# Interleaving one batch's second-table rows with the next batch's first-table rows in a gather-driven expert stage (one core)

## The chip, the cores and the metric

The kernel runs on one core of one Trainium2 chip. The metric is the device time of one execution in microseconds (us); lower is better.

## The reference, cut to what matters

Two layers of a hybrid decoder are applied to a prompt of 512 tokens and to 8 sample tokens. Each layer mixes tokens (window attention, a gated delta rule, stick-breaking attention), projects, and then runs a PEER feed-forward: for every token 8 heads choose 16 experts each out of 16384, so 128 experts per token. An expert is one row of 1024 floats in each of two tables, `u_tab` and `v_tab`:

```python
act = jax.nn.gelu(jnp.einsum('nd,ned->ne', xk, u_tab[ik]).astype(jnp.float32), approximate=False)
return jnp.einsum('ne,ned->nd', (gk * act).astype(v_tab.dtype), v_tab[ik])
```

All 128 dot products of a token must be known before its weights can go through GELU and before any of its `v` rows can be summed.

## The kernel before, in words

**Batches.** A batch is one tile of 128 prompt tokens (or the 8 samples, which take 16 gathers). Its first half, called "u", is 128 gathers: gather `n` fetches, for each of the 128 tokens (one per partition), the `u` row of its n-th expert, 128 rows of 4 KB, 512 KB in all. VectorE then takes the 128 dot products in one instruction (line 2539) and writes column `n` of `b.AV`. Its second half, called "v", is 128 gathers again, but each fetches the 128 expert rows of one token. TensorE sums them in groups of four tokens, here called quads (line 2626, `QUAD` = 32 quads of four): four 128x32 weights blocks `DR` by four gathered tiles, twice for the two halves of 512 columns, into the PSUM banks 6 and 7. Between the halves lie GELU (ScalarE), the multiplication by the gates (VectorE, at v row 1), a transpose (TensorE, at v row 2) and a copy (ScalarE, at v row 3), and ScalarE then fills the diagonals of `DR` quad by quad.

**The ring.** GpSimd issues every gather (line 2488) in the order of one list, `walked`, into a ring of `GR` = 12 tiles. Gather g waits until the user of gather g - 12 is done, by a count: `freed_by_dve` for a u row, `freed_by_pe` for a v row. A quad gives its four tiles back together. It stands in TensorE's program `LAG` = 2 steps behind its last row.

**Windows.** The program has four windows that hold prompt batches. In each, one unit (two tiles, a and b) goes through its experts, while the "prompt" lane computes the token mixers of the next unit; in the fourth the "sample" lane runs instead. `window` merges the programs by one plan of times from 0 to 1: the experts take 512 equal steps and 3 more (32 more where a sample batch is in it), the lane's stages have lengths of their own, and within a stage its ticks lie evenly. On each engine the instructions of all programs stand in the order of this plan, and each engine runs in order. At the end of a stage every engine counts `stage_over` up and then waits for all four (lines 2341 to 2357). By the lengths, the second and third quarter of a window hold the end of `heads`, `attend_a`, `attend_c`, `delta_chunks`, `delta_inverse` (32 ticks in a length of 64 out of about 606), `delta_scan`, `gated_norm`, `out_projection`, the second norm and the start of `queries`. `choose_tile`, which picks the experts, lies in the fourth quarter.

**Phases.** The list `walked` is made from phases. Before, each phase holds one half batch: u of a, v of a, u of b, v of b. Within a phase of two or more, rows would be taken in groups of four. `due` says at which step of the list a quad comes: two steps after its last row, whatever that step is.

**Where the tokens are read from.** The dots read the gathered tile in SBUF and the tokens `b.h`. From the ninth dot on (`FROM_PSUM` = 8) the tokens come from a PSUM copy `b.hp` if there is one. In the first three windows that copy lies in banks 6 and 7, which a v half needs for its sums, so

```python
elif last:
    b.hp = ps2[1 + b.part]
else:
    b.hp = ps2[3] if len(phase) == 1 else None
```

Of the kernel before, what the change touches and what calls it, by code (L numbers as in the profile page):

```python
# [35 lines left out]
GBLK = 512  # L36
# [123 lines left out]
GR = 12  # L160
NDG = 8
NDR = 4
LEAD = 4
LAG = 2
QUAD = P // 4
# [6 lines left out]
def build(nc, ins, outs):  # L172
    x_prompt, x_sample = ins["x_prompt"], ins["x_sample"]
    with ExitStack() as ctx:
        def sem(name):
            return ctx.enter_context(nc.semaphore(name))
# [4 lines left out]
        ps = [ps2[i // 2][:, (i % 2) * GBLK:(i % 2 + 1) * GBLK] for i in range(8)]  # L181
# [11 lines left out]
        gathered = [sem(f"gathered{i}") for i in range(GR)]  # L193
        freed_by_dve = sem("freed_by_dve")
        freed_by_pe = sem("freed_by_pe")
# [6 lines left out]
        diag_ready = sem("diag_ready")  # L202
# [41 lines left out]
        DR = AR.room(NDR, 4, QUAD)  # L244
# [4 lines left out]
        G_ = [AR.room(D) for _ in range(GR)]  # L249
# [16 lines left out]
        vec, act_, pe_, sp_, pool_ = nc.vector, nc.scalar, nc.tensor, nc.sync, nc.gpsimd  # L266
# [2136 lines left out]
        def paced(stage, length):  # L2403

            ticks, programs = stage
            return ticks, programs, length
# [18 lines left out]
        def experts(phases, last=False):  # L2425


            walked = []
            for phase in phases:
                rows = [(lo + (1 - lo) * (n // 4 + 1) / (b.n // 4), i, n, which, b) for i, (which, b, lo) in enumerate(phase) for n in range(b.n)]  # L2430
                walked += [(which, b, n) for _, _, n, which, b in sorted(rows, key=lambda row: row[:3])]
            batches = [b for phase in phases for which, b, _ in phase if which == "v"]
            for phase in phases:
                for which, b, _ in phase:
# [20 lines left out]
            for step, (which, b, n) in enumerate(walked):  # L2455
# [7 lines left out]
                    b.last_by_pe = Walked.by_pe  # L2463
                if which == "v" and n == b.n - 1:
                    b.flush_at = step + FLUSH_AFTER
            due = {}
            for step, (which, b, n) in enumerate(walked):
                if which == "v" and not b.sample and n % 4 == 3:
                    due.setdefault(step + LAG, []).append((b, n // 4))
            landed = lambda g: 16 * (g // GR + 1)  # L2470
            steps = len(walked) + FLUSH_AFTER
            at_step = lambda step: walked[step] if step < len(walked) else ("", None, None)
# [124 lines left out]
            def pe():  # L2597
                for step in range(steps):
                    which, b, t = at_step(step)
                    if which == "v" and b.sample:  # L2600
                        for n in range(t - LAG, b.n if t == b.n - 1 else t - LAG + 1):
                            if n < 0:
                                continue
                            g = b.of_row[n]
                            if n == 0 and b.turn > 0:
                                pe_.wait_ge(flushed, b.turn)
                            pe_.wait_ge(diag_ready, 1).then_inc(diag_ready, -1)
                            pe_.wait_ge(gathered[g % GR], landed(g))
                            for i in range(2):
                                last = pe_.matmul(ps[6 + i][0:b.rows, :], DG[n % NDG][0:b.parts, :], G_[g % GR][0:b.parts, i * GBLK:(i + 1) * GBLK],  # L2610
                                                  start=(n == 0), stop=(n == b.n - 1))
                            last.then_inc(freed_by_pe, 1)
                    if which == "v" and not b.sample:
                        if t == 2:
                            pe_.wait_ge(gated, 1).then_inc(gated, -1)
                            if b.turn > 0:
                                pe_.wait_ge(flushed, b.turn)
                            pe_.transpose(ps[6][:, 0:P], b.AV, ident).then_inc(weights_turned, 1)
                    for b, r in due.get(step, []):
                        pe_.wait_ge(diag_ready, 1).then_inc(diag_ready, -1)  # L2620
                        for j in range(4):
                            g = b.of_row[4 * r + j]
                            pe_.wait_ge(gathered[g % GR], landed(g))
                        for i in range(2):
                            for j in range(4):
                                last = pe_.matmul(ps[6 + i][j * QUAD:(j + 1) * QUAD, :], DR[:, r % NDR, j, :],  # L2626
                                                  G_[b.of_row[4 * r + j] % GR][:, i * GBLK:(i + 1) * GBLK], start=(r == 0), stop=(r == QUAD - 1))
                                if i == 1:
                                    last.then_inc(freed_by_pe, 1)
                    yield  # L2630

            return steps, {"pool": pool, "sp": sp, "dve": dve, "act": act, "pe": pe}
# [16 lines left out]
        def window(of_prompt, of_sample, phases, meanwhile=([], {})):  # L2649


            steps, programs = experts(phases, not of_prompt) if phases else (0, {})
            times = [(t, 0, "prompt") for t in when(of_prompt, 0.0, 1.0)] + [(t, 1, "sample") for stages, lo, hi in of_sample for t in when(stages, lo, hi)]
            times += [((n + 1) / steps, 2, "experts") for n in range(steps)]
# [39 lines left out]
        def tile_batch(u, i):  # L2694

            b = Batch(u.l, SLOTS, P, u.H[i], IDI[u.sets + i], u.IDT[i], GT[u.sets + i], ident, P, X[:, u.tiles[i], :], False)
            b.part = i
            b.y = outs["y_prompt"][0].rearrange("(t p) d -> p t d", p=P)[:, u.tiles[i], :]
            return b

        def sample_batch(l):

            return Batch(l, TOPK, SROWS, H2S[0:SROWS], IDI_S[0:SROWS], None, GT_S[0:SROWS], cst("gather8")[0:SROWS], NB, X[0:NB, NT, :], True)
# [23 lines left out]
               [([paced(LS.sample_norm(samples[0], rooms[0][0], m.HT), 8)], 0.0, 0.02), ([paced(rest, 50)], 0.02, 0.23), (rest_of_samples, 0.237, 1.0)], [], late)  # L2727
        for k, u in enumerate(units):
            a, b = (tile_batch(u, i) for i in range(2))
            phases = [[("u", a, 0.0)], [("v", a, 0.0)], [("u", b, 0.0)], [("v", b, 0.0)]]  # L2730
            if k == 0:
                s = sample_batch(0)
                phases = [[("u", s, 0.0)], [("v", s, 0.0)]] + phases
            if k < 3:
                own = None
                if k == 2:
                    own = Room()
                    own.u, own.m, own.normed = samples[1], rooms[1][0], None
                window(LP.token_mixers(units[k + 1], prompt_room(units[k + 1]), own), [], phases)
            else:  # L2740
                s = sample_batch(1)
                LS.ps[:] = ps[0:2]
                of_sample = [paced(LS.rows_back(samples[1], rooms[1][0]), 4)] + LS.token_mixers(samples[1], rooms[1])
                window([], [(of_sample, 0.0, 0.8)], phases + [[("u", s, 0.0)], [("v", s, 0.0)]])
# [38 lines left out]
```

## Time and profile before

| | us |
|---|---|
| median of 3 runs | 4385.27 |
| lowest and highest | 4382.79, 4403.63 |
| the profiled execution, its own time | 4403.63 |
| its span in the trace | 4401.8 |

The profiled execution is the highest of the three runs shown. Busy time in it: TensorE 60%, VectorE 57%, GpSimd 51%, ScalarE 15%. The gathers start at 938.9 us and the last starts at 4355.5 us, so the windows with experts fill 78% of the span. An engine's busy share says how full it is, not that the others wait for it; in this kernel the waits at the ring tell more. GpSimd's time at a gather is only the making of the descriptors: the transfer itself ends some us later, at the landing.

### The profile page before, as it was taken

Reading aid. Unit: us, or ns where it says so; the run is one execution under the profiler, and the core shown is the slowest. Engines: PE = TensorE matmul, PEld = TensorE weight load, DVE = VectorE, ACT = ScalarE, POOL = GpSimd, SP = SyncE. Lnnn points to the kernel's source line nnn. Section 1 sums busy time; section 2 is a strip of 40 time slices with the busy share of each in tenths; the row PEclk is TensorE's granted clock in tenths of the full one; section 3 lists DMA queues with packets and bytes.
Section 4 is the critical chain, followed back from the end, with each engine's and each line's share of the span. In section 5 each row is a group of like instructions: output and inputs, shape, how many; then the busy total and the mean of one; then the engine's idle time right before and its main releaser. Section 6 shows DMA issues by size and latency. Waiting matters only on the chain. (4 is left out here: it accounts for less than half of the span.)

```text
span 4401.8 us, 42887 instructions
## 1 busy us (share of the span) xinstructions
PE 2642.6 (60%) x12606; PEld 1464.0 (33%) x12606; DVE 2507.2 (57%) x5538; ACT 663.5 (15%) x1789; POOL 2225.6 (51%) x2244
## 2 busy tenths in 40 slices
PE   6954977739377566385755537585575134444566
PEld 2533564216233452162354216343451011111311
DVE  1227345655942966686288567716848783566302
ACT  1113112011142111112301111141110100000000
POOL 0017400024657647656766664666547655655473
PEclk8975988859678778697877868797887557666575
DMA  6524324757989999999999989999999989999895
GB/s 219 184 63 155 115 92 167 237 126 278 392 344 395 345 364 376 364 408 385 379 349 393 358 345 390 387 380 356 338 328 397 339 332 343 401 381 408 300 402 156
DMA packets 557825, 1372.44 MB, mean 312 GB/s; under 512 B 67034, under 2 KB 258787, under 8 KB 556396
## 3 DMA queue, kind: packets, MB, share of 16 engines
q0 software_dynamic: 306176, 1107.44, 65.8%
q1 hardware_dynamic: 232988, 245.48, 16.7%
q10 hardware_dynamic: 18432, 16.79, 1.1%
q8 instruction: 105, 1.72, 0.1%
q14 instruction: 124, 1.02, 0.1%
HBM read 1357.75 MB, written 11.95 MB: 311 GB/s over the span
## 5 line engine op out<-in xcount | busy, mean ns | idle before, releaser
L2488 POOL DMA_INDIRECT arena<-in_peer_u_dram,arena x1056 | 1038.4, 983 | 1161.1 <-DVE arena L2539 479.5
L2488 POOL DMA_INDIRECT arena<-in_peer_v_dram,arena x1056 | 1039.1, 984 | 601.5 <-issue 262.3
L2539 DVE CUSTOM_DVE_ANT_0 arena<-arena,banks 128x1024 f32<-128x1024 f32 x960 | 1124.5, 1218 | 70.7 <-DMA arena<-in_peer_u_dram,arena 51.9
L2626 PE MATMUL banks<-arena 128*32 128x512 f32 x4096 | 677.3, 793 | 417.6 <-DMA arena<-in_peer_v_dram,arena 405.4
L2626 PEld LDWEIGHTS banks<-arena 128*32 128x32 f32 x4096 | 146.0, 129 | 851.2 <-issue 847.6
L823 PE MATMUL banks<-arena 128*128 128x256 f32 (+1 forms) x1024 | 246.5, 402 | 28.4 <-PEq L813 28.4
L2199 POOL DMA_INDIRECT arena<-in_cache_sb_k_dram,arena x64 | 84.0, 1313 | 331.3 <-POOLq L2192 304.4
L823 PEld LDWEIGHTS banks<-arena 128*128 128x128 f32 x1024 | 203.3, 201 | 72.7 <-issue 42.0
L2539 DVE CUSTOM_DVE_ANT_0 arena<-arena 128x1024 f32<-128x1024 f32 (+1 forms) x96 | 114.5, 1229 | 175.3 <-DMA arena<-in_peer_u_dram,arena 173.3
L650 PE MATMUL banks<-arena 128*9 128x512 f32 x384 | 184.7, 639 | 31.4 <-PEq L648 18.2
L817 PE MATMUL banks<-arena 128*128 128x264 f32 (+1 forms) x768 | 175.5, 389 | 11.7 <-PEq L813 11.3
L1608 PE MATMUL banks<-arena 128*128 128x256 f32 (+1 forms) x640 | 155.7, 406 | 44.5 <-PEq L1606 40.7
L2228 PE MATMUL banks<-arena 128*4 128x256 f32 x512 | 130.0, 416 | 62.2 <-PEq L2177 57.8
L312 DVE MAX8 arena<-arena 128x8 f32<-128x128 f32 (+2 forms) x198 | 49.1, 321 | 201.8 <-SPq L2355 200.2
L817 PEld LDWEIGHTS banks<-arena 128*128 128x128 f32 x768 | 146.7, 193 | 43.1 <-issue 20.7
L729 PE MATMUL banks<-arena 128*128 128x128 f32 (+1 forms) x160 | 35.0, 389 | 207.1 <-PEq L725 207.1
L2592 ACT COPY arena<-arena 128x4 f32<-128x4 f32 x256 | 50.5, 198 | 717.4 <-PE banks L2626 578.2
L1608 PEld LDWEIGHTS banks<-arena 128*128 128x128 f32 (+1 forms) x640 | 116.0, 183 | 85.6 <-issue 57.9
L1690 PE MATMUL banks<-arena 128*128 128x256 f32 x512 | 124.8, 406 | 11.7 <-PEq L1688 11.1
L2307 DVE TENSOR_TENSOR arena<-arena 128x2048 f32<-128x2048 f32 x32 | 73.4, 2293 | 91.5 <-DVEq L2177 90.8
L1690 PEld LDWEIGHTS banks<-arena 128*128 128x128 f32 x512 | 103.9, 206 | 34.4 <-issue 18.6
L1397 PE MATMUL banks<-arena 128*128 128x128 f32 x384 | 91.2, 325 | 37.0 <-PEq L1395 32.4
(356 smaller groups left out, 3870.3 us busy)
## 6 DMA issues: line engine op xcount, KB each, us to landing
arena<-in_w_in_dram SPq DMA_DIRECT2D x52, 1024.0 KB, 13.9
arena<-in_w_ada_dram SPq DMA_DIRECT2D x24, 2048.0 KB, 9.7
arena<-in_w_out_dram SPq DMA_DIRECT2D x24, 1024.0 KB, 14.9
arena<-in_peer_wq_dram SPq DMA_DIRECT2D x24, 1024.0 KB, 11.9
arena<-in_peer_u_dram,arena POOLq DMA_INDIRECT x1056, 7.8
arena<-in_peer_v_dram,arena POOLq DMA_INDIRECT x1056, 6.8
arena<-in_cache_sb_k_dram SPq DMA_DIRECT2D x128, 128.0 KB
arena<-in_cache_sb_v_dram SPq DMA_DIRECT2D x128, 128.0 KB
```

Of the source, the lines that this page charges most:

```text
L650: last = pe_.matmul(ps[n % 2][0:R9, 0:width], CT[:, k, :], W[n % ring][:, k, :], start=(k == 0), stop=(k == KD - 1))
L817: last = pe_.matmul(ps[t % BANKS][:, 0:wide], m.W[c % ring][:, k, off:off + P], m.HT[:, k, 0:wide], start=(k == 0), stop=(k == KD - 1))
L823: last = pe_.matmul(ps[t % BANKS][0:r, 0:hi - lo], m.HT[:, k, i * P:i * P + r], m.W[c % ring][:, k, 0:hi - lo], start=(k == 0), stop=(k == ...
L1397: pe_.matmul(ps[2 + n % 2][:, hs(h)], m.T[:, i, hs(h)], m.YB[n % 2][:, hs(h)], start=True, stop=True)
L1608: last = pe_.matmul(bank(g)[0:r, 0:CW_], m.OT[:, k, i * P:i * P + r], m.W[j % ring][:, k, 0:CW_], start=(k == 0), stop=(k == KD - 1))
L1690: last = pe_.matmul(ps[h % 3][:, 0:n_], m.W[h // 2 % ring][:, k, (h % 2) * P:(h % 2 + 1) * P], m.HT[:, k, 0:n_], start=(k == 0), stop=(k = ...
L2199: pool_.indirect_dma_start(m.HALF[h % 4][:, j, :], None, rows, bass.IndirectOffsetOnAxis(ap=m.IDP[:, at:at + 1], axis=0)).then_inc(paged[h ...
L2228: last = pe_.matmul(ps[b % 2][0:NH, 0:AW], weights[:, half * HP + j, :], m.HALF[n % 4][:, j, :], start=(half == 0 and j == 0), stop=(half ...
L2307: vec.tensor_tensor(kb, kb, bc(m.QB[b], 1, HP), ALU.mult).then_inc(dve_own, 1)
L2488: pool_.indirect_dma_start(G_[g % GR][0:b.parts, :], None, tables[0 if which == "u" else 1], bass.IndirectOffsetOnAxis(ap=rows_of, axis=0) ...
L2539: vec.tensor_tensor_reduce(row, row, h, 1.0, 0.0, ALU.mult, ALU.add, b.AV[0:b.parts, n:n + 1]).then_inc(freed_by_dve, 1)
L2626: last = pe_.matmul(ps[6 + i][j * QUAD:(j + 1) * QUAD, :], DR[:, r % NDR, j, :], G_[b.of_row[4 * r + j] % GR][:, i * GBLK:(i + 1) * GBLK], ...
```

## The change

Two things change. The phases of a window become three: u of a; v of a together with u of b; v of b. And rows within such a phase alternate one by one (v row 0, u row 0, v row 1, ...) instead of in groups of four. The table `due` goes: a quad now stands at a row of its own batch, two v rows behind its last row, or at the last row of the batch. In the shared phase two v rows are four steps of the list.

```diff
             for phase in phases:
-                rows = [(lo + (1 - lo) * (n // 4 + 1) / (b.n // 4), i, n, which, b) for i, (which, b, lo) in enumerate(phase) for n in range(b.n)]
-                walked += [(which, b, n) for _, _, n, which, b in sorted(rows, key=lambda row: row[:3])]
+                rows = [(lo + (1 - lo) * (n + 1) / b.n, i, which, b, n) for i, (which, b, lo) in enumerate(phase) for n in range(b.n)]
+                walked += [row[2:] for row in sorted(rows, key=lambda row: row[:2])]
...
-            due = {}
-            for step, (which, b, n) in enumerate(walked):
-                if which == "v" and not b.sample and n % 4 == 3:
-                    due.setdefault(step + LAG, []).append((b, n // 4))
...
-                    for b, r in due.get(step, []):
-                        pe_.wait_ge(diag_ready, 1).then_inc(diag_ready, -1)
...
+                        turned = [r for r in range(QUAD) if min(4 * r + 3 + LAG, b.n - 1) == t]
+                        for r in turned:
+                            pe_.wait_ge(diag_ready, 1).then_inc(diag_ready, -1)
...
-            phases = [[("u", a, 0.0)], [("v", a, 0.0)], [("u", b, 0.0)], [("v", b, 0.0)]]
+            phases = [[("u", a, 0.0)], [("v", a, 0.0), ("u", b, 0.0)], [("v", b, 0.0)]]
```

The waits and the eight matrix products of a quad are the same lines as before, only indented further.

## Rows read from the trace of the kernel before

**Rows 1.** The page: engines, the 40 slices of the span, and DMA.
```profile
PE 2642.6 (60%) x12606; PEld 1464.0 (33%) x12606; DVE 2507.2 (57%) x5538; ACT 663.5 (15%) x1789; POOL 2225.6 (51%) x2244
...
DMA  6524324757989999999999989999999989999895
```

**Rows 2.** The page's costliest groups: gathers and dots.
```profile
L2488 POOL DMA_INDIRECT arena<-in_peer_u_dram,arena x1056 | 1038.4, 983 | 1161.1 <-DVE arena L2539 479.5
L2488 POOL DMA_INDIRECT arena<-in_peer_v_dram,arena x1056 | 1039.1, 984 | 601.5 <-issue 262.3
```

**Rows 3.** Busy time by stretch: va and ub of windows one to four.
```profile
1229.10:1412.00 182.90, 146.15 (x865) 71.10 (x865) 49.68 (x121) 68.70 (x177) 120.75 (x128) 0.85 0.94 368
1412.00:1618.20 206.20, 109.80 (x585) 94.82 (x586) 180.21 (x312) 24.59 (x40) 125.04 (x128) 0.74 0.98 363
...
2018.10:2204.90 186.80, 125.06 (x749) 54.46 (x753) 60.30 (x143) 57.37 (x178) 122.58 (x129) 0.78 0.98 383
2204.90:2407.70 202.80, 104.92 (x565) 92.04 (x558) 177.56 (x310) 24.38 (x40) 126.61 (x128) 0.74 0.98 368
...
2814.40:3005.10 190.70, 140.22 (x833) 65.98 (x831) 48.83 (x103) 72.00 (x174) 123.05 (x128) 0.84 0.97 373
3005.10:3220.20 215.10, 111.20 (x620) 95.27 (x620) 190.08 (x349) 26.39 (x58) 123.38 (x128) 0.78 0.94 343
...
3651.50:3879.10 227.60, 117.17 (x582) 30.92 (x582) 96.92 (x79) 14.77 (x76) 141.72 (x129) 0.69 1.00 382
3879.10:4110.50 231.40, 108.61 (x382) 37.02 (x382) 153.65 (x268) 10.04 (x17) 123.31 (x129) 0.69 0.99 380
```

**Rows 4.** GpSimd in order of time, va: start, us, idle before and its end.
```profile
1312.75 0.94 POOL L2488 DMA_INDIRECT arena<-in_peer_v_dram,arena  x1 [0.31 <-issue]
...
1322.21 0.94 POOL L2488 DMA_INDIRECT arena<-in_peer_v_dram,arena  x1 [2.32 <-PE banks L2626]
```

**Rows 5.** Line 2488 in va of the first window.
```profile
  PE banks L2626: 25.6, 21
...
DMA to landing us min/median/max: 5.1/6.8/7.4
```

**Rows 6.** Line 2488 in ub of the first window.
```profile
  DVE arena L2539: 61.7, 64
...
DMA to landing us min/median/max: 4.2/6.2/10.6
```

**Rows 7.** The dots of line 2539 by where they read (min/median/max ns).
```profile
L2539 DVE CUSTOM_DVE_ANT_0 arena<-arena,banks x960: 1160/1217/1240, 1056.9 to 4125.6; 128x1024 f32<-128x1024 f32 x192
L2539 DVE CUSTOM_DVE_ANT_0 arena<-arena x96: 1202/1222/1300, 947.4 to 4337.5; 128x1024 f32<-128x1024 f32 x64, 64x1024 f32<-64x1024 f32 x32
```

**Rows 8.** TensorE in order of time, one quad of the first window.
```profile
1320.03 1.92 PE L2626 MATMUL banks<-arena 128*32 128x512 f32 x16
```

**Rows 9.** Line 2488 in va of the fourth window.
```profile
DMA to landing us min/median/max: 4.9/11.4/14.6
```

**Rows 10.** Line 2626 in va of the fourth window.
```profile
L2626 PE MATMUL banks<-arena x480: 589/1057/1063, 3674.1 to 3877.8; 128*32 128x512 f32 x160
```

**Rows 11.** GpSimd in order of time while eight dots read both inputs from SBUF.
```profile
1423.26 1.12 POOL L2488 DMA_INDIRECT arena<-in_peer_u_dram,arena  x1 [0.30 <-issue]
...
1427.42 1.64 POOL L2488 DMA_INDIRECT arena<-in_peer_u_dram,arena  x1 [0.30 <-issue]
...
1429.36 1.99 POOL L2488 DMA_INDIRECT arena<-in_peer_u_dram,arena  x1 [0.30 <-issue]
...
1432.90 1.43 POOL L2488 DMA_INDIRECT arena<-in_peer_u_dram,arena  x1 [0.30 <-issue]
```

**Rows 12.** All engines in order of time, start of the third window.
```profile
2617.64 5.58 POOL L2488 DMA_INDIRECT arena<-in_peer_u_dram,arena  x1 [0.30 <-issue]
...
2617.76 1.20 DVE L2539 CUSTOM_DVE_ANT_0 arena<-arena 128x1024 f32<-128x1024 f32 x1
...
2622.59 1.23 DVE L2539 CUSTOM_DVE_ANT_0 arena<-arena 128x1024 f32<-128x1024 f32 x1 [0.18 <-issue]
```

More of the change, by code:

```diff
@@ L2618, in pe @@
                             pe_.transpose(ps[6][:, 0:P], b.AV, ident).then_inc(weights_turned, 1)
-                    for b, r in due.get(step, []):
-                        pe_.wait_ge(diag_ready, 1).then_inc(diag_ready, -1)
[L2621 to L2624, printed above, removed]
-                            for j in range(4):
[L2626 to L2629, printed above, removed]
+                        turned = [r for r in range(QUAD) if min(4 * r + 3 + LAG, b.n - 1) == t]
+                        for r in turned:
+                            pe_.wait_ge(diag_ready, 1).then_inc(diag_ready, -1)
+                            for j in range(4):
+                                g = b.of_row[4 * r + j]
+                                pe_.wait_ge(gathered[g % GR], landed(g))
+                            for i in range(2):
+                                for j in range(4):
+                                    last = pe_.matmul(ps[6 + i][j * QUAD:(j + 1) * QUAD, :], DR[:, r % NDR, j, :],
+                                                      G_[b.of_row[4 * r + j] % GR][:, i * GBLK:(i + 1) * GBLK], start=(r == 0), stop=(r == QUAD - 1))
+                                    if i == 1:
+                                        last.then_inc(freed_by_pe, 1)
                     yield
```

## The prediction, made before the change was run

> **What bounds the kernel now.** I read the page first. No engine is full: TensorE is at 60%, VectorE at 57%, GpSimd at 51%, but the DMA share stands at 0.8 to 0.9 and more in nearly every slice that has gathers [rows 1]. So the pace of the gathers sets the time, and the question is what holds that pace. The costliest groups answer half of it: GpSimd stands idle 1161 us ahead of u gathers, mostly for VectorE's dots, and 602 us ahead of v gathers [rows 2].
>
> Next I cut the span into half batches (128 gathers each) and asked for busy times by stretch. The first window's va (v of tile a) takes 182.9 us, its ub (u of tile b) 206.2 us; in the second window it is 186.8 and 202.8, in the third 190.7 and 215.1, in the fourth 227.6 and 231.4 [rows 3]. The pairs, which the change merges, are 389.1, 389.6, 405.8 and 459.0 us, together 1643.5 us. The columns after the duration are TensorE, its weight load, VectorE, ScalarE, GpSimd, clock, DMA share and GB/s. In ub VectorE is busy 180 of 206 us, in va 50 of 183; TensorE is the other way round, 110 and 146 [rows 3].
>
> The floor of the pace is GpSimd's own work: 0.94 us for a gather and 0.30 us to the next, 1.24 us [rows 4], so 256 gathers take 317.4 us. What is above that is waiting: in va 25.6 us for the quads [rows 5], in ub 61.7 us for dots [rows 6]. This looks like a case for the change: one half has VectorE to spare, the other TensorE.
>
> **The change part by part.** No gather, dot or matrix product is added or removed. Per window 120 dots of ub lose the PSUM copy of their tokens in the first three windows, since their phase now has two members. The dot itself costs the same, 1.222 against 1.217 us [rows 7]: 120 x 5 ns = 0.6 us on an engine that has slack. Two copies of ScalarE per window go, on an engine busy 15% [rows 1]: nothing.
>
> *The cost of the ring.* I number the steps of the merged phase: v row n is step 2n, u row n is step 2n + 1. Quad r uses steps 8r, 8r+2, 8r+4, 8r+6 and stands at v row 4r+5, step 8r+10. It gives back step 8r, on which gather 8r+12 waits, so from then GpSimd may issue 8r+12 to 8r+19 and then stands until quad r+1 is done. Quad r+1 needs the row of step 8r+14, which is the third gather issued after quad r. Before, in a v phase, the row that quad r+1 needs had been issued when quad r-2 was done, two quads earlier. So the same 12 tiles now hold a chain that runs through every quad:
>
> quad done, 0.30 + 2 x 1.24 = 2.8 us to the start of the third gather [rows 4], its landing 6.6 us later (between the medians of 6.8 and 6.2, [rows 5, 6]), the quad 1.9 us [rows 8], and some 0.35 us for the port, below. That is 11.6 us for 8 gathers, the lower bound. The pairs of before take 389.1 / 32 = 12.2, 12.2, 12.7 and 14.3 us for 8 gathers. Hence even the bound leaves only 0.6 to 1.1 us a cycle.
>
> The upper bound: TensorE comes to the quad at step 8r+18 only after all the lane's work planned ahead of it. Some of that waits for VectorE's tick just before, and VectorE now has the dots of odd steps up to 8r+17 ahead of that tick in its own order, each waiting for its gather. If that coupling is exact, the sixth gather after the quad must land: 0.30 + 5 x 1.24 = 6.5, port 0.7, landing 6.6, dot 1.2 [rows 7], quad 1.9: 16.9 us. Before, no quad waited behind a dot's gather.
>
> Which end is nearer? Ticks of `delta_inverse` lie 1.8 steps apart (64 of 606 in 515 steps, 32 ticks), and about ten stage ends fall into the phase, at which TensorE waits for VectorE at the same step: near the upper end. `attend_c` has a tick in some five steps: near the lower. To this comes the lane's own work on TensorE: (146 - 61) + 110 = 195 us in the first window's pair [rows 3], the 61 being 32 quads of 1.9; spread over 32 cycles it is 6.1 us, in lumps, and a lump of over 9 us makes the quad late at once, where the old ring had two quads of slack. I take 13.9 us, slightly under the middle of 11.6 and 16.9: 444.8 us a pair, 1334.4 for three against 1184.5, +149.9 us.
>
> In the fourth window landings take 11.4 us at the median in va and 4.9 at the least [rows 9], because large loads and cache pages share the engines; with fewer gathers in flight I estimate 8. The quad takes 1.92 x 1057 / 592 = 3.4 us there at the lower clock [rows 10]. Bounds: 2.8 + 8 + 3.4 = 14.2, and 6.5 + 8 + 1.2 + 3.4 = 19.1 us. The sample lane has little for TensorE, so I stay near the lower end, 15.3: 489.6 against 459.0, +30.6 us. The dots here keep their PSUM copies.
>
> *The port.* While dots read both inputs from SBUF, gathers take longer to issue: of twelve at the start of ub six take 1.02 to 1.99 us instead of 0.94 (four of the six stand in [rows 11]); the twelve take 14.0 us where 12 x 0.94 = 11.2 is usual, 2.8 us more for 8 dots, 0.35 us each. One gather took 5.58 us while four such dots ran end to end and ended with the last [rows 12], that is (5.58 - 0.94) / 4 = 1.16 us a dot. Beside dots from PSUM the median is the undisturbed 0.94. For 120 dots this is 42 us of GpSimd's time at 0.35, on top of 317; with 360 of 445 us it is mostly inside the waits of the chain, and only what falls between a quad and its third (or sixth) gather counts, 0.35 to 0.7 a cycle, as above.
>
> The Trainium skill (SBUF — State Buffer, "Who interferes with whom") says that a VectorE instruction with two SBUF inputs contends with a GpSimd instruction that reads SBUF, under an exclusive lock, and that the later one blocks until the other ends. By that rule the 5.58 us gather is as it should be, and every dot of ub could block for its whole length; the rival "port" below has this price worked out from rows.
>
> *The seams.* VectorE ends ub late: the ring stood on its dots 64 times [rows 6]. In the merged phase it keeps up, so GELU for b starts earlier; I take 5 us a window off, about four dots of 1.2 us that no longer queue there, 20 in all (bounds 0 and 10 a window). The u phase of a and v of b keep their order: 0. The quads' new place at v row 127 instead of two steps later: 0, hidden by the gathers that follow; uncovered it would be one quad, 1.9 us.
>
> Sum: 149.9 + 30.6 - 20 = +160.5 us. On the profiled execution's own 4403.6 us that is 4564; the runs' median is 18 us lower, so 4385.3 + 160.5 = 4546 us (+3.7%).
>
> **The rivals.**
>
> *Faster: the balance works.* VectorE's 230 us and TensorE's 256 us both fit into 389 us, and if lane and dots do not bind each other, every cycle runs at 11.6 us (14.2 in the fourth window): 3 x 371.2 + 454.4 = 1568.0, -75.5 and -20: 4290 us. For it: ub's wait for dots is the larger one [rows 6]. Against it: it needs TensorE never late. It decides below 12.5 us a cycle.
>
> *No change: the DMA engines set the pace anyway.* Their share is 0.94 to 1.00 in all eight halves [rows 3] and the bytes stay. Against it: the rate goes from 343 to 383 GB/s at such shares, so the share does not mean that they are full. Time: 4385 us.
>
> *Port.* Each of 128 dots blocks GpSimd for 1.16 us: 317.4 + 148.5 = 465.9 us a pair in three windows, 1397.7 + 489.6 = 1887.3, +243.8 - 20: 4609 us. Against it: the 0.35 of [rows 11].
>
> *Tight everywhere.* 16.9 and 19.1 us a cycle: 3 x 540.8 + 611.2 = 2233.6, +590.1 - 20: 4955 us. Against it: stages with wide ticks.
>
> **How the numbers follow.** My forecast 0.48, port 0.12, tight 0.10, no change 0.10, faster 0.20. Slower by over 0.5% is then 0.70, within 0.5% (about what a measurement of this kernel can tell from no change) 0.10, faster 0.20. The forecast's own range, from 12.8 and 14.3 to 15.5 and 17.0 us a cycle, is 4408 to 4754 us. The range for 8 in 10 reaches down to 4280, to take in the faster case, and up to 4800, which leaves out the tight one and what lies beyond 4280.
>
> **What would show it.** In the changed kernel's merged stretches: a pair of about 445 us (490 in the fourth window); GpSimd's idle time there ended by the quads of line 2626 and hardly by dots; VectorE waiting for landings of u rows where it had been late; the DMA share lower than 0.94; gathers of over 1 us beside dots that read arena alone. The prediction is wrong if pairs come out under 389 us, which would mean that the lane is never in the quads' way; or if gathers average over 1.4 us, which is the port; or if the stretches that the change leaves alone, u of a and v of b, move by more than 10 us.

## The result, and the profile after

The changed kernel takes 4691.69 us (median of 4 runs, 4683.56 to 4712.55) against 4386.85 us for the kernel before (4 runs): +304.8 us, a ratio of 1.0694 with a 95% interval of 1.0648 to 1.0740. The forecast was +160.5 us. Its direction and its place were right, its size was about half.

The page after, same lines as [rows 1] and [rows 2]:

```profile
PE 2739.4 (58%) x12606; PEld 1478.6 (31%) x12606; DVE 2531.7 (54%) x5538; ACT 659.7 (14%) x1783; POOL 2285.5 (49%) x2244
...
DMA  5434345479888899997869999978789999999995
...
L2484 POOL DMA_INDIRECT arena<-in_peer_v_dram,arena x1056 | 1063.0, 1007 | 1025.7 <-PE banks L2623 709.3
L2484 POOL DMA_INDIRECT arena<-in_peer_u_dram,arena x1056 | 1074.3, 1017 | 969.9 <-POOLq L2475 462.1
```

Lines have moved up by three or four: 2484 is the gather, 2535 the dot, 2623 the quad. GpSimd's idle time at the gathers has grown by 233 us, from 1762.6 to 1995.6, and its largest owner has changed: the quads of TensorE end 709 us of it, where the dots had ended 480. DMA has a trough where each of the first three shared phases lies.

Busy time by stretch: the shared phases of windows one, two, three and four, to be read against the pairs in [rows 3] (columns as there).

```profile
1232.20:1717.00 484.80, 293.94 (x1475) 179.43 (x1472) 242.96 (x445) 93.91 (x219) 270.75 (x256) 0.73 0.83 298
...
2105.40:2608.60 503.20, 264.91 (x1353) 159.56 (x1354) 250.04 (x462) 82.05 (x220) 263.99 (x257) 0.71 0.81 296
...
3001.00:3509.30 508.30, 287.70 (x1437) 172.21 (x1435) 253.91 (x466) 102.25 (x238) 270.02 (x256) 0.72 0.79 284
...
3934.00:4420.50 486.50, 223.67 (x956) 68.13 (x956) 263.11 (x363) 29.18 (x100) 260.54 (x256) 0.67 0.97 359
```

| | window 1 | 2 | 3 | 4 | sum |
|---|---|---|---|---|---|
| pair before, us | 389.1 | 389.6 | 405.8 | 459.0 | 1643.5 |
| shared phase, forecast | 444.8 | 444.8 | 444.8 | 489.6 | 1824.0 |
| shared phase, measured | 484.8 | 503.2 | 508.3 | 486.5 | 1982.8 |
| v of b before | 201.4 | 199.8 | 211.8 | 196.5 | 809.5 |
| v of b after | 189.6 | 185.8 | 205.0 | 182.1 | 762.5 |

The shared phases lose 339.3 us, v of b gives back 47.0, and u of a keeps its time (841.3 and 841.8 us over four windows): +292.8 of the 295.3 us between the two profiled executions (4403.6 and 4698.9). All other stretches together account for 2.5 us.

What ended GpSimd's idle time at the gathers of the first shared phase, and below it the dots' and the quads' own view of the same stretch:

```profile
  PE banks L2623: 141.4, 30
  issue: 66.9, 219
  DVE arena L2535: 5.8, 7
...
DMA to landing us min/median/max: 4.1/6.1/10.7
```
```profile
L2535 DVE CUSTOM_DVE_ANT_0 arena<-arena x125: 1212/1225/1284, 1251.0 to 1713.4; 128x1024 f32<-128x1024 f32 x125
...
  DMA arena<-in_peer_u_dram,arena: 221.7, 100
```
```profile
L2623 PE MATMUL banks<-arena x496: 589/1060/1063, 1265.9 to 1710.1; 128*32 128x512 f32 x166
```

Before, gathers in ub stood 61.7 us for dots [rows 6] and in va 25.6 us for quads [rows 5]. Now they stand 141.4 us for quads, in 30 of 32 cycles, and 5.8 for dots; VectorE has turned from late to waiting, 221.7 us for landings. The records of the quad's matrix products have a median of 1060 ns, where in va of the first window it was 592.

One cycle (from the end of a quad to the end of the next, eight gathers) in order of time shows the chain. The quad here is the seventeenth (r = 16), whose last row is the gather of 1480.50.

```profile
1480.50 0.94 POOL L2484 DMA_INDIRECT arena<-in_peer_v_dram,arena  x1 [0.30 <-issue]
...
1484.42 1.23 DVE L2535 CUSTOM_DVE_ANT_0 arena<-arena 128x1024 f32<-128x1024 f32 x1 [5.03 <-DMA arena<-in_peer_u_dram,arena]
...
1485.57 0.68 DVE L1433 TENSOR_TENSOR arena<-arena,banks 128x512 f32<-128x512 f32 x1
1486.17 0.68 DVE L1434 TENSOR_TENSOR arena<-arena,banks 128x512 f32<-128x512 f32 x1
...
1486.77 0.71 DVE L1438 TENSOR_TENSOR arena<-arena 128x512 f32<-128x512 f32 x1
...
1487.62 2.05 PE L1410 MATMUL banks<-arena 128*128 128x128 f32 x8 [4.63 <-PEq L1403]
...
1489.60 3.64 PE L2623 MATMUL banks<-arena 128*32 128x512 f32 x16
...
1493.50 0.94 POOL L2484 DMA_INDIRECT arena<-in_peer_v_dram,arena  x1 [5.80 <-PE banks L2623]
```

The quad's rows have all landed at 1486.1. But VectorE waits 5.03 us for the landing of an earlier u row, does the dot, then its tick of `delta_inverse` (1433 to 1438); TensorE has stood 4.63 us for that tick, does its own (line 1410), and only then the quad, 3.5 us late. GpSimd has stood 5.80 us by then. The granted clock during this quad is 0.51, the lower of the two levels (1.2 and 2.4 GHz); during the quad of [rows 8] it was 1.00. The column behind the GpSimd column is the clock:

```profile
1489.60:1493.24 3.64, 3.64 (x18) 0.66 (x17) 2.72 (x5) 0.59 (x1) 0.00 (x0) 0.51 0.68 279
```
```profile
1320.03:1321.95 1.92, 1.92 (x18) 0.48 (x17) 0.00 (x0) 1.79 (x4) 0.00 (x0) 1.00 1.03 420
```

Before, the first half of this (dot before tick) and the second (quad before gather) never met in one phase.

**The cycle, measured.** For cycles 1 to 31 of each shared phase I took four times from the trace: end of a quad to the start of the third gather after it; that gather to its landing; landing to the start of the next quad ("late"); the quad. Means in us:

| | to third gather | landing | late | quad | cycle |
|---|---|---|---|---|---|
| forecast, windows 1 to 3 | 3.1 | 6.6 | 2.3 | 1.9 | 13.9 |
| window 1 | 3.1 | 6.0 | 2.5 | 3.0 | 14.7 |
| window 2 | 3.0 | 6.3 | 3.2 | 3.1 | 15.6 |
| window 3 | 3.1 | 6.0 | 3.7 | 3.0 | 15.8 |
| window 4 | 2.8 | 7.6 | 1.6 | 3.2 | 15.1 |

The late time is uneven. In window 1 it is 0.14 us, the least that is seen, in nine of the first twelve cycles, and 4.6 us on average in the six cycles (15 to 20) in which `delta_inverse` has its products (line 1410, 1472.6 to 1556.5 us). It is also of two kinds. Its sum over the 31 cycles of window 1 is about 77 us; in 27 of them TensorE stands and waits, in 50 it does work of the lane. In window 2 it is 46 waiting and 51 working, in window 3 38 and 75. Part of the working time was itself held up by a wait just before, as in the cycle shown. But in cycles 4 and 6 of window 1 TensorE is busy all through: before quad 6 it works on the lane without a break for 15.8 us, the last 7.2 of them with all four rows landed (TensorE's own columns):

```profile
1337.82:1353.62 15.80, 15.80 (x56) 0.62 0.92 326
1346.38:1353.62 7.24, 7.24 (x31) 0.76 0.89 307
```

### The profile page after: what moved, and what is told of

The parts are those of the page before. It is cut to its first block and busy times, and to the rows that moved or that the text cites. A ratio compares the mean times of both kernels' runs of the same rounds, so it can differ in the third digit from the quotient of the medians.

```text
span 4697.2 us, 42885 instructions
## 1 busy us (share of the span) xinstructions
PE 2739.4 (58%) x12606; PEld 1478.6 (31%) x12606; DVE 2531.7 (54%) x5538; ACT 659.7 (14%) x1783; POOL 2285.5 (49%) x2244
## 5 line engine op out<-in xcount | busy, mean ns | idle before, releaser
L2484 POOL DMA_INDIRECT arena<-in_peer_v_dram,arena x1056 | 1063.0, 1007 | 1025.7 <-PE banks L2623 709.3
L2484 POOL DMA_INDIRECT arena<-in_peer_u_dram,arena x1056 | 1074.3, 1017 | 969.9 <-POOLq L2475 462.1
L2623 PE MATMUL banks<-arena 128*32 128x512 f32 x4096 | 751.2, 869 | 623.2 <-DMA arena<-in_peer_v_dram,arena 576.4
L2535 DVE CUSTOM_DVE_ANT_0 arena<-arena 128x1024 f32<-128x1024 f32 (+1 forms) x456 | 555.6, 1225 | 831.3 <-DMA arena<-in_peer_u_dram,arena 827.9
L2535 DVE CUSTOM_DVE_ANT_0 arena<-arena,banks 128x1024 f32<-128x1024 f32 x600 | 708.5, 1217 | 235.5 <-DMA arena<-in_peer_u_dram,arena 219.5
L1410 PE MATMUL banks<-arena 128*128 128x128 f32 x384 | 65.9, 327 | 91.0 <-PEq L1403 91.0
L2606 PE MATMUL banks<-arena 64*8 64x512 f32 x128 | 83.1, 821 | 22.6 <-PEq L2603 22.6
```

The lines of the kernel that those rows point to most:

```text
L1410: last = pe_.matmul(ps[n % 2][:, hs(h)], m.LM[n % 2][:, hs(h)], m.R[:, i, hs(h)], start=True, stop=True)
L2484: pool_.indirect_dma_start(G_[g % GR][0:b.parts, :], None, tables[0 if which == "u" else 1], bass.IndirectOffsetOnAxis(ap=rows_of, axis=0) ...
L2535: vec.tensor_tensor_reduce(row, row, h, 1.0, 0.0, ALU.mult, ALU.add, b.AV[0:b.parts, n:n + 1]).then_inc(freed_by_dve, 1)
```

## The experiments

Ten kernels ran. Those of one group of runs share the runs of the kernel before, whose median was 4387.55, 4387.82 and 4389.22 us in the three groups. With each kernel stand its four shared phases (or pairs), as they are worked out from its trace.

### Rows by fours in the shared phase (e_groups)

The phases of the change, the row order and the quads' places of before.

```diff
-            phases = [[("u", a, 0.0)], [("v", a, 0.0)], [("u", b, 0.0)], [("v", b, 0.0)]]
+            phases = [[("u", a, 0.0)], [("v", a, 0.0), ("u", b, 0.0)], [("v", b, 0.0)]]
```

> The kernel before, with the three phases of the change, but rows of the shared phase still taken four by four (four v rows, four u rows) and the table of due quads kept. Theory 'ring': the slowdown comes from the row-by-row order, because a quad then needs the third gather issued after the quad before it. In groups of four, the last row that quad r+1 needs (step 8r+11) may be issued as soon as quad r-1 is done, at the latest 7 gathers later: 0.3 + 7 x 1.24 + 6.0 landing + 3.0 quad = 18 us for two quads, 9 us a cycle, under the 12.2 to 12.7 us of before. So the pairs should come back to 390 to 420 us in the first three windows (485 to 508 in the changed kernel) and the whole to 4330 to 4480 us. Theory 'port' (dots that read both inputs from SBUF hold up the gathers): this order has as many such dots, so it stays near the changed kernel, over 4600 us. Theory 'sharing' (any phase in which TensorE and VectorE both hang on the gathers in program order is slow, whatever the order of rows): also near 4690 us.

Measured: 4412.32 us, ratio 1.0045 (1.0021 to 1.0069); pairs 399.1, 405.7, 397.9, 463.5 us. GpSimd's waits in the first pair (line 2488 is the gather):

```profile
  issue: 73.4, 241
  PE banks L2626: 33.4, 8
  DVE arena L2539: 16.4, 8
```

33.4 us in 8 cycles instead of 141.4 us in 30. 280 of the 305 us belong to the order of rows and to the quads' place, which is two steps behind the last row here and four in the changed kernel; e_lag0, below, tells these two apart. Sharing a phase costs 25 us by itself, and as many dots read both inputs from SBUF here. "Sharing" falls, and "port" as the main cause.

### Rows by twos (e_pairs)

The same kernel with `(n // 2 + 1) / (b.n // 2)` as the key of the order.

> Three phases, rows of the shared phase by twos (two v, two u), quads two steps behind their last row: the middle between the changed kernel (by ones, 4692 us) and rows by fours (4412 us). Theory 'ring': the row a quad needs is the second gather issued after the quad before it instead of the third, so every cycle still runs through the chain of quads: 3.1 - 1.24 = 1.9, landing 6.1, quad 3.0, late by 1 to 2.5 (it stands two steps behind its last row, not four) is 12.0 to 13.5 us: 4400 to 4540 us, and the gathers' waits for quads are between 40 and 140 us a pair. Rival 'any break of the fours costs all': as with single rows, over 4620.

Measured: 4450.49 us, ratio 1.0144 (1.0111 to 1.0176); pairs 421.6, 419.8, 424.3, 451.9 us, 13.2 us a cycle in the first. By ones 4692, by twos 4450, by fours 4412: the cost falls as the row that a quad needs moves forward, from the third gather behind the quad before it, to the second, to one issued earlier. The first of these steps is not the order alone, since the quads' place moves from four steps behind the last row to two. With every quad at its last row, the order alone is worth 100 us: 4477 by ones (e_lag0) and 4377 by fours (e_groups_lag0).

### A ring of 10 tiles, changed kernel (e_ring10) and kernel before (e_before_ring10)

```diff
-GR = 12
+GR = 10
-        G_ = [AR.room(D) for _ in range(GR)]
+        G_ = [AR.room(D) for _ in range(12)]
```

> The changed kernel with a ring of 10 tiles instead of 12 (the two other tiles stay unused). Theory 'ring': the row that a quad needs is now the fifth instead of the third gather issued after the quad before it, 2 x 1.24 = 2.5 us later; part of it falls into time in which the quad was late anyway (about 3 us in two thirds of the cycles), so 1.3 to 2.5 us a cycle over 128 cycles in the shared phases, +170 to +320 us, and a little more in the other phases: 4860 to 5050 us. Theory 'lane' (TensorE's and VectorE's own order sets the pace and the depth of the ring does not matter): under +80 us, under 4770.

> The kernel before with a ring of 10 tiles, the control to the changed kernel's +392 us with 10. Theory 'ring': in a v phase quad r+1 needs row 4r+7, which with 10 tiles is the second gather after quad r-1: 0.3 + 1.24 + 6.5 + 2.0 to 3.0 = 10 to 11 us for two quads, below the 11.7 us that two take now, so nothing binds at every quad and only slack goes: +20 to +120 us, 4400 to 4510. Rival 'the depth costs the same in any order': also +300 us or more, over 4690.

Measured: the changed kernel 5083.3 us, ratio 1.1608 (1.1572 to 1.1644), 392 us more than with 12; the kernel before 4484.12 us, 1.0225 (1.0168 to 1.0282), 96 us more. First shared phase with 10 tiles:

```profile
  PE banks L2623: 239.8, 31
...
1228.90:1798.30 569.40, 297.07 (x1473) 187.07 (x1473) 241.87 (x443) 94.24 (x220) 257.42 (x257) 0.69 0.71 254
```

The two tiles are worth four times as much under the new order. The cycle's parts in window 1 are 5.5, 6.4, 2.9 and 2.9 us, together 17.6: the row needed is the fifth gather, 2.3 us later, and all of that is paid. I had expected part of it to be swallowed by the late time; that is 2.9 us now where it was 2.5, 3.4 where it was 3.2, and shrinks only a little in windows 3 and 4 (3.7 to 3.5, 1.6 to 1.2). The result lies 33 us over the upper end of the range. If the late time were only the lane's own long pieces, rows that land later would hide much of it. So a part moves with the landings, as it does through the dots in the cycle shown; how large that part is, this run does not show.

### Quads at their last row (e_lag0)

```diff
-turned = [r for r in range(QUAD) if min(4 * r + 3 + LAG, b.n - 1) == t]
+turned = [r for r in range(QUAD) if 4 * r + 3 == t]
```

> The changed kernel, with each quad of a prompt batch placed at its last row instead of two v rows (four steps) later. Theory 'ring with coupling': of a cycle of 14.7 to 15.8 us in the changed kernel, 2.5 to 3.7 us are time in which all four rows have landed and TensorE is still in the lane's work or waits for it; with the quad four steps earlier less of that work is ahead of it, and the dots ahead are five or fewer: this part falls to about 1 us, 2 us less a cycle, 128 cycles, so about 4435 us (4380 to 4520). Theory 'lumps': the late quads come from single long pieces of the lane's work on TensorE wherever the quad stands; then under 100 us are won, over 4590. Theory 'port': no change, 4690 us.

Measured: 4477.08 us, ratio 1.0209 (1.0181 to 1.0238), 215 us less than the changed kernel; shared phases 431.1, 429.2, 427.9, 466.9 us. The late time falls from 2.5, 3.2, 3.7 and 1.6 us to 0.6, 0.9, 0.8 and 0.5, the other parts stay (3.3, 6.3 and 2.9 in window 1). So two v rows of lag, which are four steps in a shared phase, cost most of the loss: they put two dots, and the lane's work of four steps, between landed rows and their quad. In windows 1 and 2 TensorE never waits within the late time that is left; all of it is work of the lane. The sum came out a little above my 4435 since I had put 2 us a cycle on all 128 cycles; in the fourth window a cycle fell by 0.6.

### Short dots (e_short_dots)

The changed kernel, in which the dots of tile b in the first three windows take the first 64 of 1024 columns, so that those sums lack the rest.

```diff
+ s = slice(0, 64) if not b.sample and b.part == 1 and b.hp is None else slice(0, D)
- vec.tensor_tensor_reduce(row, row, h, 1.0, 0.0, ...
+ vec.tensor_tensor_reduce(row[:, s], row[:, s], h[:, s], 1.0, 0.0, ...
```

> The changed kernel, but the dots of the second tile in the first three windows take 64 of the 1024 columns, so their values are incomplete; they still wait for the same gathers, stand at the same places and free the same tiles. They hold VectorE and the port for some 0.15 us instead of 1.2. Theory 'coupling through the landing' (a quad is late because TensorE waits for the lane's ticks of VectorE, which stand behind dots that wait for their gathers): the waiting for the landing stays; only the dot's own 1.1 us in some cycles and about 0.35 us of port go: 0.5 to 1.5 us of 15.6 in 96 cycles, 50 to 140 us: 4550 to 4640. Theory 'VectorE's time or the port': the late quads go with the dots: at least 2.5 us a cycle, 240 us, under 4450.

Measured: 4612.21 us, ratio 1.0503 (1.0447 to 1.0559), 79 us less than the changed kernel; shared phases 453.3, 469.1, 484.5, 485.6 us. First shared phase (the quads are line 2624 here):

```profile
  PE banks L2624: 138.3, 31
...
1233.70:1687.00 453.30, 281.83 (x1469) 172.53 (x1466) 120.17 (x445) 93.66 (x219) 242.45 (x256) 0.75 0.86 316
```

VectorE is busy 120 us instead of 243, its load is gone, and gathers still stand 138 us for quads: how long the dots take matters little to them. What the dots wait for is the same as before. The cycle in window 1 falls by 0.9 us, of which 0.4 lies before the third gather (the port) and 0.5 in the late time. The rival "VectorE's time or the port" asked for at least 240 us; it falls as the main cause.

### The PSUM copy away, phases as before (e_port)

```diff
-                        b.hp = ps2[3] if len(phase) == 1 else None
+                        b.hp = ps2[3] if b.part == 0 else None
```

> The kernel before, phases unchanged, but the second tile's dots of the first three windows read their tokens from SBUF throughout instead of from PSUM from the ninth dot on: 360 dots more with both inputs in SBUF, as in the changed kernel. Theory 'port is small' (0.35 us a dot, as at the start of ub before, and part of it inside waits for dots): 360 x 0.35 = 126 us at most; ub has 48 us of waiting above GpSimd's floor in which most of it hides: 0 to +70 us, 4390 to 4460, 15 us a window. Theory 'port is large' (1.16 us a dot, since dots run end to end here): 360 x 1.16 = 418 less the slack, over +200 us, over 4590.

Measured: 4416.85 us, ratio 1.0072 (1.0042 to 1.0102): 29 us. The gathers of the first ub, line and waits:

```profile
L2488 POOL DMA_INDIRECT arena<-in_peer_u_dram,arena x128: 934/1366/1991, 1421.1 to 1637.2; - x128
its engine sat idle before it (us, times) until:
  issue: 39.0, 128
```

The median gather takes 1.37 us instead of 0.94, 53.7 us more of GpSimd's busy time (178.7 against 125.0), 0.45 us a dot. And not one gather waits for a dot any more: GpSimd has become the slower of the two, and ub takes 217.7 instead of 206.2 us. The price is real, but 42 of the 54 us went into waits that were there already. In the changed kernel the same 120 dots cost 25 us of busy time a shared phase (270.8 against 120.8 + 125.0 in [rows 3]).

### Towards a faster kernel (e_before_lag0, e_groups_lag0, e_mixed)

All three put each quad at its last row: `due.setdefault(step, ...)` instead of `step + LAG`. The first keeps the four phases, the second has three with rows by fours, the third has three in the first and third window only.

> The kernel before with each quad at its last row instead of two steps later, phases unchanged. In a v phase gathers wait 26 us for quads. Theory 'late by what stands ahead': part of it goes, 5 to 15 us a phase, eight phases: 4270 to 4350 us. Rival 'lane first': TensorE waits for each landing at once and the lane's work is held up: 4380 to 4480.

> Three phases, rows by fours, and each quad placed at its last row instead of two steps later (step 8r+3 instead of 8r+5). Theory 'a quad in the order of TensorE is late by what stands ahead of it': the 33 to 46 us that gathers still wait for quads in a shared phase shrink, 10 to 25 us a phase: 4320 to 4390 us, a version a little faster than the kernel before. Rival 'lane first': now TensorE stands at the quad while the rows are still on their way, the lane's work behind it comes later, and the stage ends come later: no gain or a loss, 4400 to 4500.

> Quads at their last row everywhere, rows by fours in shared phases in the first and third window only, the four phases of before in the second and fourth. By the stretches measured, the shared pair by fours takes 388.3 and 388.0 us in the first and third window against 395.2 and 401.0 with separate phases, and 406.4 and 456.4 in the second and fourth against 382.1 and 454.9. If these stretches add up, about 20 us under the kernel with separate phases and quads at their last row: 4350 to 4375 us, a ratio of 0.992 to 0.998. Rival 'noise of one trace': 4375 to 4390, a ratio of 0.998 or more.

| | us | ratio | pairs, us |
|---|---|---|---|
| e_before_lag0 | 4379.53 | 0.9975 (0.9952 to 0.9998) | 395.2, 382.1, 401.0, 454.9 |
| e_groups_lag0 | 4377.25 | 0.9966 (0.9940 to 0.9992) | 388.3, 406.4, 388.0, 456.4 |
| e_mixed | 4372.27 | 0.9963 (0.9946 to 0.9979) | 390.1, 379.2, 387.0, 455.6 |

Each is faster than the kernel before by 0.25 to 0.4%, too close to each other to rank. For e_before_lag0 I had expected 37 us or more; it gave 8. In its first va gathers still wait 30.0 us for quads (25.6 before), in its second 19.3 (27.3 before): with separate phases a lag of two rows is cheap. Rows by fours gain more from quads at their last row: 35 us, from 4412 to 4377. For e_mixed I had expected 20 us less than e_before_lag0, and it is 7 us less, across two groups of runs; this does not tell a gain from none.

## Why the prediction was right, and where it fell short

- *The chain.* "The same 12 tiles now hold a chain that runs through every quad": shown. It stood on the numbering of steps; GpSimd waits for quads in 30 of 32 cycles, and the third gather starts 3.1 us after the quad, as added up. Moving the row needed (e_ring10, and e_groups_lag0 against e_lag0) moves the time as the chain says.
- *The coupling.* The upper bound came from dots standing ahead of the lane's tick. It exists, as the cycle in order of time shows, and e_short_dots tells it from VectorE's load. It is not alone: in the three windows TensorE waits in 111 of 288 us of late time, and in the rest it does the lane's work, some of it in lumps like the 15.8 us before quad 6, which the prediction had named as well. I chose 13.9 from 11.6 to 16.9. That leaves 2.3 us for it; measured are 2.5, 3.2 and 3.7. The choice "slightly under the middle" was mis-sized by 0.83 us on average, 96 x 0.83 = 80 us.
- *The quad.* This term failed most clearly: 1.9 us from [rows 8] against a mean of 3.05. The row was a quad of a well-filled va, where the granted clock was 0.85 and TensorE busy 146 of 183 us, and it was the best kind of quad even there: the mean quad of va before was 2.3, 2.5 and 2.3 us in windows 1 to 3, so some 0.5 of the 1.15 us could have been read from the trace of before. In the shared phase TensorE is busy 294 of 485 us, the granted clock is 0.73, and the median product takes 1060 ns, as in [rows 10], which I had used for the fourth window only. 96 cycles by 1.15 us are 110 us. Of the 32 quads of window 1 seven take 1.92 us, at a granted clock of 1.00, and 13 take over 3.5 us, at 0.50 to 0.53; eight of these 13 start right behind 4.4 to 9.4 us in which TensorE stood, the others behind work of the lane. So most slow quads are ones that had waited, in the piece that everything hangs on.
- *The landing* was taken 0.5 us too long, which took back 48 us of these. Together 80 + 110 - 48 = 142 of the 162 us by which the three phases exceeded the forecast (1496.3 against 1334.4); the rest is the first cycle and the ends of the phases, which the means leave out.
- *The fourth window*: 15.3 us forecast, 15.2 measured (486.5 / 32). Here the quad was priced at the lower clock. The estimated landing of 8 was 7.6.
- *The port*: 0.35 us a dot forecast from [rows 11]; e_port shows 0.45 with the dots end to end, the changed kernel 0.2. The rival at 1.16 a dot falls: gathers average 1.06 us in the first shared phase. In the first three shared phases 183 of 768 gathers take over 0.99 us, and every one of them ends 0.80 to 0.83 us after the end of a VectorE instruction that reads arena alone, in 162 cases a dot; of the 16 gathers beside a dot from PSUM none does. The Trainium skill (SBUF — State Buffer, "Who interferes with whom") has the rule that a VectorE instruction with two inputs in SBUF and a GpSimd instruction that reads SBUF block each other, the later one until the other ends. The traces agree for the held gathers: the maximum of 1.99 us is one gather of 0.94 held by nearly one dot. As they show it, a gather is mostly held by the rest of a dot that already runs, so the mean is far below the dot's length. The gather of 5.58 us in [rows 12] was held through four dots; in e_port, with dots end to end too, none took over 1.99 us, and why they differ is not shown.
- *The seams*: 20 us forecast, 47.0 measured. v of b gained 11.8, 14.0, 6.8 and 14.4 us. I had said that a move of over 10 us in these phases would make the prediction wrong, and in three windows it was over 10. The sign is as said, and in window 1 the gain lies at the start of the phase, where gathers waited 22.5 us for the first quads (1618 to 1660 us) and now wait 10.8 (1717 to 1760 us):

```profile
POOL arena L2488 <- PE banks L2626: 22.5, 2, 18.2
```
```profile
POOL arena L2484 <- PE banks L2623: 10.8, 4, 4.3
```

Those first quads stand behind GELU, which waits for the last dot of b. The term was under half of what it is.
- *The signs to look for.* Waits for quads, VectorE waiting for u rows, and gathers over 1 us were as foretold. The DMA share fell below 0.94 in three windows (0.79 to 0.83) but not in the fourth (0.97).
- *The rivals.* "The balance works" needed under 12.5 us a cycle: no window came near with rows by ones, while rows by fours with quads at their last row reach 12.1 in two windows. "No change" falls with the time, and the DMA share of 0.79 to 0.83 goes with it. "Tight everywhere" overshot: 15.2 to 15.9 lies under its 16.9.
- *Two readings* of the prediction were wrong, without weight for the sum. Of GpSimd's 1161 us ahead of u gathers the dots ended 480, which is not most of it; 468 were other waits (line 2479 of GpSimd's own program), 423 of them before the first gather. And the gather of 5.58 us did not end with the fourth dot but 0.8 us after it.

That 4692 us lies within the range of 4280 to 4800 owes something to the range's width: the sum was short by 144 us, and both large errors went the same way.

The error in method: for the term that lies in the chain I took the best quad that I saw, not one as it is after a wait, though [rows 10] had its price.

## What to carry to other kernels

When two consumers share a ring, write down for each release which later issue depends on it, and count how many issues lie between a release and the row that the next release needs; a change in the order of a list can turn that from "issued long ago" into "third in line", with no instruction added. A fixed lag in rows of one stream becomes a longer lag in steps when another stream is woven in, and everything woven in stands ahead of the release. Price the work inside such a chain from a row of the same work after a wait: here 3.64 us and not 1.92.

## What was not expected of the hardware

TensorE's quad (eight products of 128x32 by 128x512, 16 records in the trace) took 1.92 us at a granted clock of 1.00 and 3.64 us at 0.51, behind a stretch in which TensorE had stood 4.63 us and done 2 us of work. And a VectorE instruction that reads both inputs from SBUF holds the issue of an indirect gather: every gather of the first three shared phases that took over 0.99 us ended 0.80 to 0.83 us after the end of such an instruction. With dots end to end the median issue is 46% longer (1366 against 937 ns); beside dots that read one input from PSUM it is not.
